# Preparation of the 32 gathered tokens: fewer transfers, spread over rounds of the first expert table

### Which function is being tuned?

```python
def peer(xn, w_pq, sub_keys, expert_u, expert_v):
    q = (xt @ w_pq).reshape(t, PK_HEADS, 2, PK_DQ // 2)
    scores = jnp.einsum('thpc,hpnc->thpn', q, sub_keys)
    s1, i1 = lax.top_k(scores[:, :, 0], PK_TOPK)
    s2, i2 = lax.top_k(scores[:, :, 1], PK_TOPK)
    ...
    top_s, sel = lax.top_k(cand_s, PK_TOPK)
    idx = jnp.take_along_axis(cand_i, sel, axis=-1)
    gates = jax.nn.softmax(top_s, axis=-1)
    ...
        pre = jnp.einsum('tkd,td->tk', expert_u[i_blk], x_blk)
        act = jax.nn.gelu(pre, approximate=False) * g_blk
        return jnp.einsum('tk,tkd->td', act, expert_v[i_blk])
```

### What was edited?

The expert numbers and the gates of the 32 tokens go into one DRAM buffer and one SBUF tile of three planes, so that each group reads them back with one transfer in place of two. The read-back of the scales and input rows of group g follows round 52+g (the rounds of the first table are counted from 0), the norm weights follow round 56, and the picks of groups 0 and 1 and those of groups 2 and 3 come ahead of rounds 58 and 59. The store of the scales has a semaphore of its own. 17 issues become 13, and the rounds from 52 to 59 are written out where they were loops.

```diff
-        few_index = sb("few_index", [P, 2, FEW_STEPS], U32)
-        few_gate = sb("few_gate", [P, FEW_STEPS])
+        few_pick = sb("few_pick", [P, 3, FEW_STEPS], U32)
+        few_index, few_gate = few_pick[:, 0:2], few_pick[:, 2].bitcast(F32)
...
-            act.dma_start(few_scales, stat[FEW_FROM:P, 15:16]).then_inc(few_written, 16)
+            act.dma_start(few_scales, stat[FEW_FROM:P, 15:16]).then_inc(scales_written, 16)
...
             act.wait_ge(ids_ready, 1)
-            act.dma_start(few_ids, ids[FEW_FROM:P]).then_inc(few_written, 16)
-            act.dma_start(few_gates, gates_out.rearrange("p (h b) r -> p h b r", b=TB)[FEW_FROM:P, :, TB - 1, :]
+            act.dma_start(few_picks[:, 0:2], ids[FEW_FROM:P]).then_inc(few_written, 16)
+            act.dma_start(few_picks[:, 2].bitcast(F32),
+                          gates_out.rearrange("p (h b) r -> p h b r", b=TB)[FEW_FROM:P, :, TB - 1, :]
                           ).then_inc(few_written, 16)
-            with act.Fori(FEW_ROUND, FEW_ROUND + 6) as i:
-                expert_round(i)
-            act.wait_ge(few_written, 16 * 3)
...
+            act.wait_ge(scales_written, 16)
+            for g in range(FEW_GROUPS):
+                at = slice(g * FEW, (g + 1) * FEW)
+                expert_round(FEW_ROUND + g)
+                act.dma_start(x_few[at], h_spill[MANY:SEQ, :]).then_inc(few_rows_in, 16)
+                act.dma_start(few_stat[at], few_scales).then_inc(few_read, 16)
+            expert_round(FEW_ROUND + 4)
+            act.dma_start(few_rows, norm_ffn.partition_broadcast(P)).then_inc(few_rows_in, 16)
+            expert_round(FEW_ROUND + 5)
+            act.wait_ge(few_written, 16 * 2)
             for g in range(FEW_GROUPS):
                 at = slice(g * FEW, (g + 1) * FEW)
                 picks = slice(g * FEW_STEPS, (g + 1) * FEW_STEPS)
-                act.dma_start(few_index[at], few_ids.rearrange("s q h r -> s q (h r)")[:, :, picks]).then_inc(few_read, 16)
-                act.dma_start(few_gate[at], few_gates.rearrange("s h r -> s (h r)")[:, picks]).then_inc(few_read, 16)
-                act.dma_start(few_stat[at], few_scales).then_inc(few_read, 16)
-                act.dma_start(x_few[at], h_spill[MANY:SEQ, :]).then_inc(few_rows_in, 16)
-            act.dma_start(few_rows, norm_ffn.partition_broadcast(P)).then_inc(few_rows_in, 16)
-            with act.Fori(FEW_ROUND + 6, CHUNKS // 2) as i:
+                act.dma_start(few_pick[at], few_picks.rearrange("s q h r -> s q (h r)")[:, :, picks]).then_inc(few_read, 16)
+                if g % 2 == 1:
+                    expert_round(FEW_ROUND + 6 + g // 2)
+            with act.Fori(FEW_ROUND + 8, CHUNKS // 2) as i:
                 expert_round(i)
...
-            dve.wait_ge(few_read, 16 * 3 * FEW_GROUPS)
+            dve.wait_ge(few_read, 16 * 2 * FEW_GROUPS)
...
-            pool.wait_ge(few_read, 16 * 3 * FEW_GROUPS)
+            pool.wait_ge(few_read, 16 * 2 * FEW_GROUPS)
```

More of the change, by code:

```diff
@@ L135, in build @@
           positions, norm_ffn, keep_c, mix_c, norm_cols, conv_cols, sub_keys_t, ab_cols, dn_norm, ret_gn_w,
-          ret_gn_b, norm_final, out, h_spill, gate_map, few_ids, few_gates, few_scales):
+          ret_gn_b, norm_final, out, h_spill, gate_map, few_picks, few_scales):
     with ExitStack() as ctx:
@@ L494, in build @@
         few_rows_in, x_few_ready, few_landed = sem("few_rows_in"), sem("x_few_ready"), [sem(f"few_landed{b}") for b in range(FEW_SLOTS)]
+        scales_written = sem("scales_written")
         few_done, few_pre, few_gelu = sem("few_done"), sem("few_pre"), sem("few_gelu")
@@ L595, in _ @@
                 sp.wait_ge(gates_placed[tb], 16 * PK_HEADS * TOPK)
-            sp.wait_ge(few_written, 16 * 3)
+            sp.wait_ge(few_written, 16 * 2)
             for buf in range(2):
@@ L838, in _ @@
             act.wait_ge(ids_ready, 1)
-            act.dma_start(few_ids, ids[FEW_FROM:P]).then_inc(few_written, 16)
-            act.dma_start(few_gates, gates_out.rearrange("p (h b) r -> p h b r", b=TB)[FEW_FROM:P, :, TB - 1, :]
+            act.dma_start(few_picks[:, 0:2], ids[FEW_FROM:P]).then_inc(few_written, 16)
+            act.dma_start(few_picks[:, 2].bitcast(F32),
+                          gates_out.rearrange("p (h b) r -> p h b r", b=TB)[FEW_FROM:P, :, TB - 1, :]
                           ).then_inc(few_written, 16)
-            with act.Fori(FEW_ROUND, FEW_ROUND + 6) as i:
-                expert_round(i)
-            act.wait_ge(few_written, 16 * 3)
-            def by_group(x):
-                return x.rearrange("(g s) n -> g s n", g=FEW_GROUPS)
+            act.wait_ge(scales_written, 16)
[8 more added lines that the diff above has]
+            act.wait_ge(few_written, 16 * 2)
             for g in range(FEW_GROUPS):
@@ L1402, in _ @@
                 weigh(w)
-            few_picks = picks_all.rearrange("p k (h b) r -> p k h b r", b=TB)[:, :, :, TB - 1, :]
-            dve.scalar_tensor_tensor(ids_f[:, 0], few_picks[:, 0], float(N_KEYS), few_picks[:, 1], ALU.mult, ALU.add)
+            few_chosen = picks_all.rearrange("p k (h b) r -> p k h b r", b=TB)[:, :, :, TB - 1, :]
+            dve.scalar_tensor_tensor(ids_f[:, 0], few_chosen[:, 0], float(N_KEYS), few_chosen[:, 1], ALU.mult, ALU.add)
             dve.drain()
@@ L1448, in few_weigh @@
                 dve.wait_ge(few_gelu, 1)
-                dve.tensor_tensor(few_act[:], few_act[:], few_gate[:], ALU.mult)
+                dve.tensor_tensor(few_act[:], few_act[:], few_gate, ALU.mult)
                 dve.drain()
@@ L1996 @@
     args.append(nc.dram_tensor("gate_map", (P * CHUNKS * MANY, 1), F32, kind="Internal").ap())
-    args.append(nc.dram_tensor("few_ids", (FEW, 2, PK_HEADS, TOPK), U32, kind="Internal").ap())
-    args.append(nc.dram_tensor("few_gates", (FEW, PK_HEADS, TOPK), F32, kind="Internal").ap())
+    args.append(nc.dram_tensor("few_picks", (FEW, 3, PK_HEADS, TOPK), U32, kind="Internal").ap())
     args.append(nc.dram_tensor("few_scales", (FEW, 1), F32, kind="Internal").ap())
```

### What does the profiler show before the change?

How to read it: one execution, slowest core, us unless ns; L and a number is a source line. 1 busy time by engine, 2 the same in 40 slices (tenths; PEclk the granted TensorE clock), 3 DMA queues, 4 the chain that set the end, 5 groups by cost and what they waited for, 6 DMA issues and landing times.

```text
span 2122.0 us, 38323 instructions
## 1 busy us (share of the span) xinstructions
PE 2051.0 (97%) x12266; PEld 1879.2 (89%) x12266; DVE 1635.8 (77%) x2501; ACT 1082.9 (51%) x1450; POOL 722.4 (34%) x423
## 2 busy tenths in 40 slices
PE   7999999879999999999999989999999999999997
PEld 7888778878789999999999989999999899999785
DVE  6885776985557888888888656889889788888755
ACT  6543566234434755545554544555555555555454
POOL 0030200000000878788888860222222233333000
PEclk9999998999999999999999999999999999999998
DMA  5755558206555777777777776899999889999453
GB/s 200 254 178 179 178 174 312 70 33 217 187 178 169 211 207 206 212 208 207 206 213 207 213 218 240 308 351 344 349 347 340 294 303 334 359 334 337 158 179 139
DMA packets 171858, 496.19 MB, mean 234 GB/s; under 512 B 48624, under 2 KB 49040, under 8 KB 169872
## 3 DMA queue, kind: packets, MB, share of 16 engines
q1 hardware_dynamic: 117056, 413.39, 56.5%
q0 software_dynamic: 51200, 67.25, 12.1%
q10 hardware_dynamic: 3536, 14.78, 1.9%
HBM read 476.31 MB, written 19.04 MB: 233 GB/s over the span
## 4 chain that ended last, share of the span: by engine, by line
PE 82%; DMA 8%; DVE 5%; ACT 2%; issue 1%; DVEq 1%; ACTq 0%; SPq 0%
PE ps L260 27%; PE ps L265 14%; PE ps L1880 13%; PE ps L1885 7%; DMA raw<-in_v_table 6%; PE ps L286 5%; PE ps L280 5%; PE ps L281 5%; DVE lo L240 2%; ACT hi L234 1%; DMA arena<-in_u_table,few_index 1%; PE ps L1775 1%; PE ps L362 1%; PE ps L1783 1%; PE ps L1731 1%
## 5 line engine op out<-in xcount | busy, mean ns | idle before, releaser
L234 ACT ACTIVATE hi<-raw 128x1024 fp32r<-128x1024 f32 x724 | 767.4, 1061 | 874.7 <-PE ps L260 405.0
L240 DVE TENSOR_TENSOR lo<-raw,hi 128x1024 fp32r<-128x1024 f32 x724 | 891.6, 1235 | 357.4 <-ACT hi L234 328.9
L260 PE MATMUL ps<-act_pair,hi 128*128 128x448 f32 (+1 forms) x2816 | 655.9, 375 | 5.7 <-ACT hi L234 5.7
L1618 POOL DMA_INDIRECT gate_map<-gate_in_sb x256 | 473.5, 1850 | 409.9 <-DVEq L1383 334.3
L260 PEld LDWEIGHTS ps<-act_pair,hi 128*128 128x128 f32 x2816 | 505.6, 189 | 55.2 <-ACT hi L234 5.9
L265 PEld LDWEIGHTS ps<-act_pair,lo 128*128 128x128 f32 x2816 | 372.4, 191 | 18.7 <-DVE lo L240 3.6
L265 PE MATMUL ps<-act_pair,lo 128*128 128x224 f32 (+1 forms) x2816 | 375.7, 276 | 1.7 <-DVE lo L240 1.7
L1880 PE MATMUL ps<-stage,hi 128*128 128x448 f32 x1024 | 233.0, 369 | 3.4 <-ACT hi L234 1.9
L1880 PE MATMUL ps<-act_pair,hi 128*128 128x448 f32 x1024 | 229.6, 366 | 1.0 <-ACT hi L234 1.0
L1635 POOL DMA_INDIRECT arena<-in_u_table,few_index x64 | 100.1, 1564 | 318.9 <-DVE keep L1433 276.8
L1880 PEld LDWEIGHTS ps<-stage,hi 128*128 128x128 f32 x1024 | 183.7, 189 | 18.5 <-issue 2.8
(11 more groups left out here) (253 smaller groups left out, 1683.1 us busy)
## 6 DMA issues: line engine op xcount, KB each, us to landing
raw<-in_expert_u SPq DMA_DIRECT2D x256, 512.0 KB, 3.5
raw<-in_v_table SPq DMA_DIRECT2D x256, 512.0 KB, 6.7
raw<-in_w_in_cols SPq DMA_DIRECT2D x64, 512.0 KB, 3.2
raw<-in_w_in_rows SPq DMA_DIRECT2D x48, 512.0 KB, 3.3
raw<-in_w_out SPq DMA_DIRECT2D x32, 512.0 KB, 3.3
raw<-in_w_pq SPq DMA_DIRECT2D x32, 512.0 KB, 3.3
raw<-in_w_gate SPq DMA_DIRECT2D x32, 512.0 KB, 3.8
gate_map<-stage SPq DMA_DIRECT2D x1, 14336.0 KB, 41.1
```

Of the source, the lines that this page charges most:

```text
L234: act.activation(hi[:, use, :], raw[:, slot, :], ACT.Copy).then_inc(hi_ready, 1)
L240: dve.tensor_tensor(lo[:, use, :], raw[:, slot, :], hi[:, use, :].bitcast(F32), ALU.subtract).then_inc(lo_ready, 1)
L260: mm = pe.matmul(first_tokens(out_ap), hi[:, use, d8 * P:(d8 + 1) * P], first_tokens(act_pair[:, d, :]), start=(d == 0), stop=False)
L1618: pool.indirect_dma_start(gate_map, bass.IndirectOffsetOnAxis(ap=place[0:n, unit, r:r + 1], axis=0), gates_out[0:n, unit, r:r + 1], None, ...
```

### What were the times without the change?

| | |
|---|---|
| median of 3 runs | 2121.04 us (2120.6 to 2125.63) |
| profiled execution, its own time | 2123.82 us |
| span of the profiled execution | 2122.0 us |
| TensorE matmul busy | 2051.0 us (97%) |
| VectorE busy | 1635.8 us (77%) |
| ScalarE busy | 1082.9 us (51%) |
| GpSimd busy | 722.4 us (34%) |
| mean rate of all transfers | 234 GB/s |
| chain that ended last: TensorE | 82% of the span |
| chain that ended last: waits for transfers | 8% of the span |

### What happened to the run time?

Change in run time: -0.42%.

| | before | after |
|---|---|---|
| median, runs of one chip | 2121.04 us (2118.89 to 2125.73, 7 runs) | 2115.16 us (2112.47 to 2116.51, 7 runs) |
| profiled execution, its own time | 2123.82 us | 2115.16 us |
| span | 2122.0 us | 2113.3 us |
| TensorE matmul busy | 2051.0 us | 2046.6 us |

The ratio of the times is 0.9958, with a 95% interval from 0.9946 to 0.9971. Of 2121 us that is 8.9 us less, between 6.2 and 11.5; the two medians stand 5.9 us apart, the two spans 8.7. The quotient of the two medians is 0.9972, just outside that interval, so the size of the gain is known to some 3 us and not better. That there is a gain is clear: the slowest run after is faster than the fastest before.

What follows compares the result with a forecast made beforehand. TensorE was taken to bound the kernel in the first table; 2121.0 - 7.7 us lost at the row of issues = 2113.3, said as 2113.5 us for a small part given back in the second table; range 2110.5 to 2118.5 us.

Steps and rivals of the forecast that it cites:

- What bounds the kernel there: First table: TensorE works without a gap, one tile in 2.52 us, except once, at ScalarE's row of 17 issues.
- The size: TensorE at the row of issues: two tiles take 12.75 us where the usual pace takes 5.05, 7.7 us lost.
- What an issue costs: ScalarE, first table: rows and scales about 0.47 + 0.45 us a pair; picks perhaps 2.4 us a pair.
- How much is hidden: First table: ScalarE idles 1.46 us ahead of a tile; a rounded tile lies ready 2.1 us; TensorE should not stand.
- The clock: TensorE after its 5.68 us stand: eight matmuls take 3.35 us, not 1.80; with the change its clock should not fall.
- What was given back: Second table, where the chain of waits goes through loads: some small part given back, so 2113.5 and not 2113.3 us.
- The way to a slower kernel: Gathers shifted against the second table's loads: two more waits of about 9 us would give 2131 us.
- The rival of fewer transfers: 13 issues in one row: fewer transfers count, so changed kernel's time or a quarter of the gain above, TensorE idle under 1 us.

### Why was the prediction right?

The main cause of the outcome: ScalarE issued 17 transfers in one row, 9.8 us long, in which it rounded no tile. TensorE, with about one tile in hand, stood for 5.7 us and then lost another 2.0 us, as its next matmuls ran at the lower clock. The change puts one or two issues at a time into the idle time that ScalarE has in each tile, and the 7.7 us are gone. The kernel went from 2121.04 to 2115.16 us (ratio 0.9958, 0.9946 to 0.9971). That the spread does it, and not the smaller number of transfers, is shown: with the old 17 transfers at the new places the kernel took 2115.55 us beside an old kernel at 2123.42 (ratio 0.9958), and with the new 13 in one row it took 2121.5 (ratio 0.9989, interval up to 1.0001).

The traces of six kernels say the same more sharply. The table has, in us of one execution each, the last rounding ahead of the row's place, the first matmul of the second table, the time from the one to the other, the time from there to the start of the second table's last matmuls, and the rest of the execution.

| kernel | rounding | second table | between | in it | behind it |
|---|---|---|---|---|---|
| old, 17 transfers in one row | 1255.62 | 1329.6 | 74.0 | 654.2 | 138.2 |
| changed, 13 spread | 1255.17 | 1321.4 | 66.2 | 655.3 | 136.6 |
| 13 in one row | 1255.36 | 1328.0 | 72.6 | 657.3 | 135.3 |
| 17 spread | 1256.85 | 1323.1 | 66.2 | 657.0 | 135.2 |
| old row cut in two | 1257.54 | 1325.1 | 67.6 | 655.2 | 136.7 |
| old row, rounds written out | 1257.24 | 1330.7 | 73.5 | 655.8 | 136.8 |

With 17 transfers or 13, the spread takes the same 66.2 us. Against the old kernel's 74.0 the spread saves 7.8, the cut 6.4, the merging in one row 1.4 and the written-out rounds 0.5, each within 0.1 us of what the matmul timelines around the row's place give (7.7, 6.4, 1.3 and 0.5).

- **What bounds the kernel there.** The forecast said that TensorE works through the first table without a gap but for this one, a tile in 2.52 us, so that time lost there is lost at the end. That held: the second table began 8.2 us earlier, and the execution ended 8.7 us earlier.
- **The size.** The sum was 7.7 us, from two tiles that took 12.75 us in place of 5.05. In the new trace they take 5.05. The forecast of 2113.5 us was 1.7 us under the measured median, inside its range of 2110.5 to 2118.5; the ratio that 7.7 us stand for, 0.9964, lies in the measured interval.
- **What an issue costs.** ScalarE took 0.4 to 1.0 us for each transfer of the old row. For a pair of pick transfers the forecast allowed 2.4 us, as if a merged one cost what its two parts had. It was 1.31 and 1.20 us: a merged issue takes 0.55 to 0.78 us, about what that of the index alone took. This term was too large, and nothing hung on it, since even four issues in one gap (2.5 us, in the run with the transfers apart) delayed a rounding by 0.2 us and TensorE by nothing.
- **How much is hidden.** The forecast counted 1.46 us in which ScalarE idles ahead of a tile and 2.1 us by which a rounded tile lies ready before TensorE wants it. Cutting the old row in two, 8 and 9 issues of about 4.4 and 4.9 us, left 0.4 and 0.9 us of loss, and a row of 2.5 us left none, so by estimate a row of some 4 us is free. One round in the middle of the row had 6.4 of the 7.7 us (2116.01 us, ratio 0.9962).
- **The clock.** Its fall belongs to the long gaps. TensorE's matmuls came at the lower level after gaps of 3.6, 4.9 and 5.7 us in three kernels, with a granted clock of 0.83 in the 20 us around each, and the clock stayed at 1.00 with gaps of 0.12 and 0.65 us. The Trainium skill, in TensorE: Matmul & The Clock Gate, What's actually happening, has it that the gate knows two levels, 2.4 and 1.2 GHz, and that activity is what holds it at the upper one; the trace agrees: eight matmuls take 3.35 us after the gap where they take 1.80 otherwise, and from their start to that of the next group 3.15 where it is 1.64, at a granted clock of 0.50.
- **What was given back.** The forecast allowed 0.2 us for a small loss in the second table, whose chain goes through loads. By the starts of its matmuls the changed kernel took 1.1 us longer there (8.2 us ahead at its first, 7.1 at its last). That the shift did this is not shown, and the table speaks against it: the old row with its rounds written out began the second table later than the old kernel and still took 1.6 us longer over it, and the six kernels differ there by up to 3.1 us in no order of the shift. Behind the second table, where the change touches nothing, they differ by 3.0 us. That the end came 8.7 us earlier, a us more than the 7.7 saved, is chance as far as the runs show.
- **The way to a slower kernel.** The forecast's danger was that the gathers, moved forward, meet the second table's loads and add two waits of 9 us. They did not come. TensorE's idle time there that waited for rounded tiles went from 2.9 to 4.0 us, the longest wait 1.4.
- **The rival of fewer transfers.** By the Trainium skill, DMA: Bandwidth & Descriptors, Rules for kernel authors, many small transfers are to be coalesced into large ones, as the small pay mostly overhead. Here merging by itself, in one row, took 1.3 us off the 7.7 us lost in the trace and no time that the runs could tell. The same page says, under Issuing engines are not separate DMA queues, that what an issue takes on its sequencer is usually small beside the transfer; in the old row it was 0.4 to 1.0 us against 3.3 to 5.3 us to landing, and yet the issues, one behind the other, set the time, because the landings overlapped, with an issue every half us, and the issues did not.

Two expectations missed in part. With the rounds written out and the row left whole, 5.7 us of idle time were expected and 4.85 came, for a loss of 7.2 us. For the 13 transfers in one row 3 to 5 us of loss and 2118 to 2120 us were expected, and 6.4 and 2121.5 came: the row was 8.0 us long and not 7.1, and the clock cost 2.8 us, not up to 2. A shorter gap had the larger price in clock, so that 3.6 us of idle time cost 6.4 and 5.7 cost 7.7.

### What carries over to other kernels?

When an engine with compute work also issues transfers, count the row of issues as its busy time, at about 0.5 us each, and compare it with the lead that its reader has; a row within the lead is free. What goes beyond it is paid in full and, where TensorE's gap grows to some microseconds (here at 3.6 us, not at 0.65), once more in its clock. Before transfers are merged or moved elsewhere, cut the row: one round of work in its middle had most of the gain here. A gap of 3.6 to 5.7 us on TensorE cost here its idle time plus 2 to 3 us.

### What did the runs show of the hardware?

- The time to issue went with what was issued just before. The read of 32 rows of 8 KB took 0.31 us as the first of a pair and 0.44 to 0.53 inside the old row (once 0.87 in the row of 13); the scales took 0.43 to 0.47 us behind a gate transfer or a row transfer, and 0.60 or 0.61 right behind a merged pick transfer. Why, was not tried.
- Three gaps of TensorE, of 3.6, 4.9 and 5.7 us, cost 2.8, 2.4 and 2.0 us more than they lasted. The whole loss, 6.4, 7.2 and 7.7 us, so varies less than the gap does. The windows of one us say why (the number behind POOL is the granted clock); here the one in which it fell and the one in which it rose, for the gap of 5.7, then 3.6, then 4.9 us:

```profile
1264.00:1265.00 1.00, 0.00 (x0) 0.00 (x0) 0.00 (x0) 0.00 (x0) 0.00 (x0) 0.63 0.64 134
1271.00:1272.00 1.00, 1.00 (x9) 0.97 (x9) 0.15 (x1) 0.64 (x1) 0.00 (x0) 0.96 0.87 274
1263.00:1264.00 1.00, 0.00 (x0) 0.00 (x0) 0.00 (x0) 0.32 (x1) 0.00 (x0) 0.75 1.09 231
1270.00:1271.00 1.00, 1.00 (x6) 0.90 (x5) 1.00 (x1) 0.00 (x0) 0.00 (x0) 0.83 0.95 377
1265.00:1266.00 1.00, 0.00 (x0) 0.00 (x0) 0.00 (x0) 0.00 (x0) 0.00 (x0) 0.87 0.76 189
1272.00:1273.00 1.00, 1.00 (x7) 0.98 (x7) 0.05 (x1) 0.42 (x1) 0.00 (x0) 0.72 0.78 246
```

  Between these windows the clock stands at 0.50, and just outside them at 1.00. It fell while TensorE still idled, and rose, by estimate from these means, at about 1271.1, 1270.3 and 1272.6 us, with TensorE at work again since 1267.20, 1264.79 and 1267.93. So the work at the lower level lasted 3.9, 5.5 and 4.6 us, and half of each is near the 2.0, 2.8 and 2.4 us lost. The longer gap let more of the slow stretch pass while TensorE had nothing to do.
